# Start of the weight stream, tables, bias and norm rows of an encoder layer on eight cores

### What does this kernel compute?

```
proj = x @ w_in                       # c_h, c_b, c_c, dq, dk, dv, mq, gl
out_a = (c_b * conv3(c_c * c_h)) @ w_conv_out
p = softmax(q1 k1 / 8 + bias) - lam * softmax(q2 k2 / 8 + bias)   # 8 heads, T5 bias by distance
out_b = rms_norm(p @ v) @ w_diff_out
out_c = softmax(mq mk / 16) @ mv @ w_mem_out                      # 256 memory tokens, 4 heads
x = layer_norm(a * x + (ga * out_a + gb * out_b + gc * out_c) @ w_o)
x = layer_norm(a * x + relu(x @ w_mlp1)**2 @ w_mlp2)
```

### What was edited?

- The stream begins with `xT 0` and `dk0 0` in turns, in pieces of 256, 256 and 512 KB, then come `xT 1`, `dk0 1`, then `xo`, then `dq0`. `chunk dk0 0`, `bias`, `chunk dk0 1` lead the order, `dq0`, `gl0`, `gl1` follow. The first `dk0` chunk and later `dk`, `cc`, `ch` chunks go pass by pass: hi x hi waits for `hi` alone, and only the pass that reads the weight's `lo` waits for it.
- The nine tables come as two DMAs (`buckets`, 32 x 584 fp32; `tables`, 128 x 753 fp32), issued when the first piece of `dk0` has landed.
- Each band group is loaded once, to the lower 64 partitions (512 KB); ScalarE copies it to the upper 64 in a new step `band`, behind `split dk1 0` and between `fold mq1` and `split cc1 0`.
- The norms' rows come as 8 rows of 2 KB with 8 rows of a selection matrix (32 KB in all). Four TensorE products over 8 partitions (`ln 0` to `ln 3`, behind `wo 1` and `wo 2`) spread them to 128 partitions, ScalarE copies each from PSUM.

```diff
-FIRST = 3
+FIRST = 2
+PIECES = ((0, 1), (1, 2), (2, KH))
...
 ORDER = """
+chunk dk0 0; split xT 1; split dk0 1; bias 0; bias 1
+chunk dk0 1; xo; kT 0 0; kT 0 1; kT 0 2; kT 0 3; lam
 chunk dq0 0
-chunk dk0 0; xo; bias 0; bias 1
-chunk dq0 1; stage dq0; lam
-chunk gl0 0; split xT 1; fold dq0
+chunk dq0 1; stage dq0
+chunk gl0 0; fold dq0
 chunk gl0 1; stage gl0
-chunk gl1 0; split dk0 1; fold gl0
+chunk gl1 0; fold gl0
 chunk gl1 1; stage gl1
-chunk dk0 1; kT 0 0; kT 0 1; kT 0 2; kT 0 3; fold gl1
-chunk dq1 0; split dk1 0
+chunk dq1 0; fold gl1; split dk1 0; band 0
...
-chunk mq0 0; fold mq1; split cc1 0
+chunk mq0 0; fold mq1; band 1; split cc1 0
...
 chunk wo 0
-chunk wo 1
-chunk wo 2
+chunk wo 1; ln 0; ln 1
+chunk wo 2; ln 2; ln 3
...
-            sp.dma_start(xo_raw[:], xo).then_inc(xo_loaded, 16)
-            for k in range(KH):
-                sp.dma_start(tile(raw[SLOT[0]], k), tile(stream[0], k)).then_inc(tile_ready[0][k], 16)
-            for k in range(KH):
-                for c in (1, 2):
-                    sp.dma_start(tile(raw[SLOT[c]], k), tile(stream[c], k)).then_inc(tile_ready[c][k], 16)
+            for i in range(len(PIECES)):
+                for c in range(FIRST):
+                    sp.dma_start(piece_of(raw[SLOT[c]], i), piece_of(stream[c], i)).then_inc(tile_ready[c][i], 16)
             for c in range(FIRST, len(CHUNKS)):
                 before = SLOT_BEFORE[c]
+                if c == XO_BEFORE:
+                    sp.dma_start(xo_raw[:], xo).then_inc(xo_loaded, 16)
...
-            for dst, src in ((rb, rel_bias), (onehot_sb[:], onehot), (ident[:], identity), (fold[:], fold_rows),
-                             (lam_in[:], lam_p.to_broadcast([P, 4 * DK])), (subln, subln_g), (gate_bias, b_gate),
-                             (taps, conv_w), (pair[:], pairs)):
-                pool.dma_start(dst, src).then_inc(small_loaded, 16)
+            pool.wait_ge(tile_ready[1][0], 16)
+            pool.dma_start(buckets_sb[:], buckets).then_inc(small_loaded, 16)
+            pool.dma_start(tables[:], table).then_inc(small_loaded, 16)
...
-                for comp in range(2):
-                    src = bass.AP(bias_rows.tensor, 4 * group * BIAS_ROW, [[1, T], [BIAS_ROW, 4], [1, S]])
-                    pool.dma_start(band[half_rows(comp)], src).then_inc(band_ready[group], 16)
+                src = bass.AP(bias_rows.tensor, 4 * group * BIAS_ROW, [[1, T], [BIAS_ROW, 4], [1, S]])
+                pool.dma_start(band[half_rows(0)], src).then_inc(band_loaded, 16)
...
-                    pool.wait_ge(part_done, mix_no["mix_mem", 3] + 1)
-                    for j in range(2):
-                        pool.dma_start(ln_sb[half_rows(j)].rearrange("p r d -> p (r d)"),
-                                       ln_rows[j:j + 1].to_broadcast([T, 4 * NB])).then_inc(rows_loaded, 16)
+                    wait_turned(pool, z_folds[-1])
+                    pool.dma_start(ln_in[:], ln_rows).then_inc(ln_loaded, 16)
...
+                elif kind == "band":
+                    act.wait_ge(band_loaded, 16 * (s[1] + 1))
+                    act.activation(band[half_rows(1)], band[half_rows(0)], ACT.Copy).then_inc(band_ready, 1)
+                elif kind == "ln":
+                    wait_turn(act, s)
+                    act.activation(ln_sb[:, s[1], :], bank(s)[:], ACT.Copy).then_inc(bank_free(s), 1)
...
                     if c >= FIRST:
-                        wait_split(pe, name, half)
+                        pe.wait_ge(hi_ready, split_count(name, half))
...
+                    for w_part, x_part in ((w_both[0], xT_hi), (w_both[0], xT_lo), (w_both[1], xT_hi)):
+                        if w_part is w_both[1]:
+                            wait_split(pe, name, half)
...
+                elif kind == "ln":
+                    t = take_bank(s)
+                    pe.wait_ge(ln_loaded, 16)
+                    pe.wait_ge(part_done, mix_no["mix_mem", 3] + 1)
+                    pe.matmul(t[:], ln_in[:, NB + s[1] * P:NB + (s[1] + 1) * P], ln_in[:, 0:NB], start=True,
+                              stop=True).then_inc(turn_done, 1)
```

More of the change, by code:

```diff
@@ L153 @@
 SPLIT_NO = {s: i for i, s in enumerate(SPLITS)}
-CHUNKS = [("dq0", 0), ("xT", 0), ("dk0", 0)] + [
-    s[1:] for s in SCHEDULE if s[0] == "split" or s[0] == "chunk" and s[1:] not in SPLIT_NO][1:]
+CHUNKS = [("xT", 0), ("dk0", 0)] + [
+    s[1:] for s in SCHEDULE if s[0] == "split" or s[0] == "chunk" and s[1:] not in SPLIT_NO]
 CHUNK_NO = {s: i for i, s in enumerate(CHUNKS)}
@@ L158 @@
 W_NO = {s: i for i, s in enumerate(W_CHUNKS)}
+XO_BEFORE = min(CHUNK_NO[s] for s in W_CHUNKS if s[0][:2] in ("dq", "cb", "gl", "mq", "cc", "ch"))
 HI_ORDER = [s for s in SPLITS[1:] if s[0] not in SPECIAL]
@@ L217, with build @@
 FOLD_BLOCKS = [b for b in ACC_BLOCKS if b in FOLDED]
+TABLES = {"ident": P, "fold": T, "pair": 2 * P, "lam": 4 * DK, "gate_bias": 3 * KT, "taps": 3 * KT, "subln": 1}
+PLACE = {n: slice(sum(list(TABLES.values())[:i]), sum(list(TABLES.values())[:i + 1])) for i, n in enumerate(TABLES)}
+TABLE = sum(TABLES.values())
 PART_USE = {"dk0": 0, "dk1": 1, "mix_x": 2, "z": 4, "mix_mem": 5, "rows": 6}
-def build(nc, stream, xo, x_rows, onehot, rel_bias, lam_p, subln_g, b_gate, conv_w, ln_rows, identity, fold_rows,
-          pairs, out, bias_rows):
+def build(nc, stream, xo, x_rows, buckets, table, ln_rows, out, bias_rows):
     with ExitStack() as ctx:
@@ L292, in build @@
         diag = [at(f"diag{i}", R + 42.3125 + i / 4, [P, T], F32) for i in range(2)]
[L293 to L297, removed]
+        tables = at("tables", R + 42.8125, [P, TABLE], F32)
+        small = at("small", R + 45.875, [P, 132], F32)
+        fold_lam = at("fold_lam", R + 46.4375, [P, T], F32)
+        ident, fold, pair, lam_in, gate_bias, taps, subln = (tables[:, PLACE[n]] for n in TABLES)
+        pair = pair.rearrange("p (a b) -> p a b", b=P)
+        taps = taps.rearrange("p (w c) -> p w c", w=3)
+        onehot_sb, rb = buckets_sb[:, HEADS:], buckets_sb[:, 0:HEADS]
         sign = small[:, 0:1]
-        subln = small[:, 1:2]
         eps_col = small[:, 2:3]
@@ L345, in build @@
         bias_stored = sem("bias_stored")
-        band_ready = [sem(f"band_ready{i}") for i in range(2)]
+        band_loaded, band_ready = sem("band_loaded"), sem("band_ready")
         conv_step, y_ready = sem("conv_step"), sem("y_ready")
@@ L360, in wait, with split_count @@
                 eng.wait_ge(s, value)
-        def split_count(name, half, k=KH - 1):
+        def split_count(name, half, piece=len(PIECES) - 1):
             i = SPLIT_NO[name, half]
-            return 2 * k + i + 1 if i < 2 else 2 * (KH - 1) + i + 1
+            return 2 * piece + i + 1 if i < FIRST else 2 * (len(PIECES) - 1) + i + 1
         def wait_split(eng, name, half):
@@ L552, in split_hi @@
                 act.activation(dest, raw[SLOT[c]][:], ACT.Copy).then_inc(hi_ready, 1)
[L554 to L557, removed]
+            for i in range(len(PIECES)):
+                for c in range(FIRST):
+                    act.wait_ge(tile_ready[c][i], 16)
+                    act.activation(piece_of(first_hi[c], i), piece_of(raw[SLOT[c]], i), ACT.Copy).then_inc(hi_ready, 1)
             def staging(name):
@@ L724, in prepare_lambda @@
                 dve.wait_ge(lam_step, 4)
[L725 removed]
+                dve.tensor_scalar(fold_lam[:], fold, sign, None, ALU.mult).then_inc(fold_ready, 1)
             def after_fold(s):
@@ L975, in chunk @@
                         wait(pe, acc_free[b % 2], b // 2)
-                    for k in range(KH):
+                    if kind in ("cc", "ch"):
+                        for i, (x_part, w_part) in enumerate(((x66_hi, w_both[0]), (x66_lo, w_both[0]), (x66_hi, w_both[1]))):
+                            if i == 2:
+                                wait_split(pe, name, half)
+                            for k in range(KH):
+                                mm = pe.matmul(a[0:TH, :], x_part[:, KH * half + k, :], tile(w_part, k),
+                                               start=first and i == 0 and k == 0, stop=last and i == 2 and k == KH - 1)
+                    for k in range(KH if kind not in ("cc", "ch") else 0):
                         kk = KH * half + k
                         start, stop = first and k == 0, last and k == KH - 1
-                        if c == 0:
-                            pe.wait_ge(tile_ready[0][k], 16)
-                        if kind in ("cc", "ch"):
-                            mm = three_pass(a[0:TH, :], (x66_hi[:, kk, :], x66_lo[:, kk, :]), [tile(v, k) for v in w_both],
-                                            start, stop)
-                        elif kind == "dv":
+                        if kind == "dv":
                             for i in range(4):
@@ L1204 @@
             "x_rows": np.ascontiguousarray(by_halves(own[1:T + 1]).reshape(P, NB)),
-            "onehot": onehot_buckets(core),
+            "buckets": np.concatenate([a["rel_bias"], onehot_buckets(core)], axis=1),
```

(3 more changed lines are left out.)

115 lines of the change are left out of this document (68 added, 47 removed).

### Where does the old version spend its time?

One profiled execution on the slowest core, in us unless ns is written; L12 is line 12 of the kernel. 1 busy time (PEld: TensorE's weight loads), 2 busy tenths in 40 slices (PEclk: granted clock), 3 DMA queues, 4 the chain that ended last, 5 costly groups with the idle time before them and its releaser, 6 DMA issues.

```text
span 368.6 us, 4531 instructions; the slowest of 8 cores (353.7 to 368.6 us)
## 1 busy us (share of the span) xinstructions
PE 306.5 (83%) x1892; PEld 186.8 (51%) x1892; DVE 86.4 (23%) x144; ACT 90.5 (25%) x153; POOL 18.1 (5%) x35
## 2 busy tenths in 40 slices
PE   2598299899979997888999997999959986756683
PEld 1384167468646755455776496765525643211121
DVE  0145303533262065344000453000240000000004
ACT  1233202442450164361213563121001111100000
POOL 7000100010003000000400000010000000000000
PEclk9999889899999998789999999999997999999997
DMA  7799999999999699199997499999999999999980
GB/s 188 203 348 350 310 305 325 295 325 282 278 320 348 204 309 365 66 334 333 317 385 307 151 322 341 323 349 234 391 317 339 344 347 342 348 335 342 396 370 30
DMA packets 17747, 111.66 MB, mean 303 GB/s; under 512 B 2152, under 2 KB 2440, under 8 KB 5056
## 3 DMA queue, kind: packets, MB, share of 16 engines
q1 hardware_dynamic: 16560, 107.49, 86.1%
q0 software_dynamic: 1168, 3.89, 4.6%
HBM read 111.09 MB, written 0.28 MB: 302 GB/s over the span
## 4 chain that ended last, share of the span: by engine, by line
PE 59%; DMA 27%; DVE 5%; issue 4%; ACT 3%; SPq 2%; DVEq 0%; ACTq 0%
DMA raw<-stream 27%; PE acc L996 20%; PE part L894 6%; PE part L895 5%; PE part L896 5%; PE part L969 3%; ACT w_hi L552 3%; PE turn L1040 2%; PE acc L894 2%; PE acc L987 2%; PE part L959 2%; PE acc L895 2%; PE acc L896 2%; PE turn L1020 2%; PE turn L894 1%
## 5 line engine op out<-in xcount | busy, mean ns | idle before, releaser
L996 PE MATMUL acc<-raw,xo_raw 128*64 128x256 f32 x384 | 51.4, 414 | 15.5 <-DMA raw<-stream 15.5
L996 PEld LDWEIGHTS acc<-raw,xo_raw 128*64 128x64 f32 x384 | 27.0, 146 | 35.2 <-issue 13.4
L969 PE MATMUL part<-raw,h 128*64 128x512 f32 x128 | 30.8, 604 | 13.4 <-DMA raw<-stream 13.4
L996 PE MATMUL acc<-raw,x 128*64 128x256 f32 x256 | 32.4, 405 | 5.3 <-DMA raw<-stream 5.3
L704 DVE TENSOR_TENSOR w_lo<-raw,w_hi 128x2048 fp32r<-128x2048 f32 x11 | 25.2, 2292 | 28.9 <-ACT w_hi L552 28.8
L894 PE MATMUL part<-xT_hi,w_hi 128*128 128x512 f32 x64 | 26.2, 409 | 4.3 <-DVE w_lo L709 4.3
L996 PEld LDWEIGHTS acc<-raw,x 128*64 128x64 f32 x256 | 18.4, 145 | 17.4 <-DMA raw<-stream 7.4
L969 PEld LDWEIGHTS part<-raw,h 128*64 128x64 f32 x128 | 7.8, 136 | 35.3 <-DMA raw<-stream 26.1
L895 PE MATMUL part<-xT_lo,w_hi 128*128 128x512 f32 x64 | 25.6, 401 | 0.0
L896 PE MATMUL part<-xT_hi,w_lo 128*128 128x512 f32 x64 | 25.5, 398 | 0.0
L552 ACT ACTIVATE w_hi<-raw 128x2048 fp32r<-128x2048 f32 x11 | 20.9, 1904 | 11.6 <-PE acc L896 7.3
(11 more groups left out here) (162 smaller groups left out, 387.1 us busy)
## 6 DMA issues: line engine op xcount, KB each, us to landing
raw<-stream SPq DMA_DIRECT2D x98, 1024.0 KB, 19.4
raw<-stream SPq DMA_DIRECT2D x12, 256.0 KB, 9.9
band<-bias_rows POOLq DMA_DIRECT2D x4, 512.0 KB, 14.1
ln_sb<-ln_rows POOLq DMA_DIRECT2D x2, 512.0 KB, 13.6
raw<-stream SPq DMA_DIRECT2D x2, 512.0 KB, 28.0
xo_raw<-xo SPq DMA_DIRECT2D x1, 264.0 KB, 2.8
rows<-x_rows POOLq DMA_DIRECT2D x1, 256.0 KB, 8.1
out<-rows SPq DMA_DIRECT2D x2, 128.0 KB, 1.7
```

The costliest lines, as they stand in the source:

```text
L969: mm = pe.matmul(dst[half_rows(j), :], lhs[:, 2 * half + k, :], tile(w, 2 * k + j), start=half == 0 and k == 0, stop=half == n - 1 and k == 1)
L996: mm = pe.matmul(a[half_rows(j), 0:NH], lhs, w[:, k * NB + j * NH:k * NB + (j + 1) * NH], start=start, stop=stop)
```

### What were the times without the change?

| what | value |
|---|---|
| median of 3 runs | 372.0 us (370.65 to 372.72) |
| the profiled execution | 370.64 us |
| its span on the slowest core (core 4) | 368.6 us |
| spans of the 8 cores | 353.7 to 368.6 us |
| TensorE busy | 306.5 us, 83% |
| VectorE, ScalarE, GpSimd busy | 86.4, 90.5, 18.1 us |
| DMA moved | 111.66 MB, mean 303 GB/s |

### What was expected?

Stream bounds the front, TensorE up to the last DMA dent, the stream behind it. Front 12.6 + passes 4.0 - band copy 1.9 + norm rows 4.6 = 19.3 us off 372.0: 352.7 us, within 348.0 to 361.0.

### Faster or slower?

Faster: a run takes 4.6% less time than it did.

The changed kernel takes 355.34 us, the median of 4 runs (352.67 to 355.71), against 371.62 (370.65 to 372.72) before. The ratio is 0.954, with a 95% interval of 0.947 to 0.960. The profiled execution took 352.67 us, its span on the slowest core (core 2) is 350.6 us. The forecast was 352.7 us within 348.0 to 361.0: the gain is 16.3 us where 19.3 stood, and 18.0 between the two profiled executions.

What follows compares the result with a forecast made beforehand.

Steps and rivals of the forecast that it cites:

- The mechanism: Whole kernel: stream late at the front, TensorE holds the stream in the dents, stream is the bound behind the last dent.
- Front: Up to gl3 1: 6.5 us buffer slack plus 3.8 and 2.3 of stream gain, 12.6 us faster, bounds 8.8 and 15.8.
- The start: First 15 us of the stream: fewer small pieces and table DMAs give back 3.8 us.
- Half a band: Front: 0.52 MB less of band 0 on the software queue saves the stream 2.3 us.
- Passes: ch0 1 and ch1 1: TensorE begins with hi alone, saving two waits, 4.0 us, bounds 0 and 4.1.
- Band copy 1: Ahead of split cc1 0: ScalarE's copy delays scores 4 and scores 5, 1.9 us slower, bounds 0 and 3.6.
- Norm rows: Behind the last dent: 1.05 MB less at the software queue's price, 4.6 us faster, lower bound 3.1.
- The spreading products: Stage around wo: four products cost TensorE 1.9 us, hidden, with TensorE catching up with the stream some five chunks later.
- The tables: Front: issued some 5 us later, needed by bias at 19.3 us, no cost while they come within 13 us.
- rival (3): Front: tables starve behind the stream and stop TensorE at bias; slower than before if they land behind 52 us; chance 0.04.
- Dents: DMA idle places, 16.3 us before: they cover TensorE's gain of 14.7 us, leaving some 8 us in all.
- the marks set for "wrong": bias waiting for tables; DMA share 0.7 in first 15 us; TensorE idle over 2 us each before gl2 or gl3.

Runs made afterwards that it cites:

- e4: Changed kernel, but TensorE waits for lo before it begins a chunk, as before; 0.965 of the kernel before.
- e6: Changed kernel with the copy of band 1 moved ahead of chunk dk1 1; 0.948 of the kernel before.
- e8: Changed kernel with the second dk0 key chunk put back behind gl1; 0.979 of the kernel before.
- e12: e6 with the split of cc1 1 moved behind turn_p 5 and diag 7, that of ch1 0 behind turn_p 6; 350.2 us, 0.931 of before.
- e2: Changed kernel with the norm rows as before: 1 MB by two repeating GpSimd DMAs, no spreading products; 0.965 of the kernel before.
- e3: Changed kernel with the norm rows as one 1 MB transfer in SyncE's queue, distinct rows, ahead of up1 0; 0.957 of the kernel before.
- e9: Changed kernel with the tables as eight small DMAs at the start, without the wait; 0.955 of the kernel before.
- e10: Changed kernel with the third 512 KB piece of both first chunks cut into two of 256 KB; 0.953 of the kernel before.
- e5: Changed kernel with both band halves loaded again and no ScalarE copies; 0.958 of the kernel before.
- e1: The changed kernel unedited, run again for comparison; 358.3 us, 0.950 of the kernel before.
- e7: e6 with diag 7 ahead of the split of ch1 0 and the split of cc1 1 behind scores 6; 0.947 of the kernel before.
- e11: e2 with the norm rows read by GpSimd from a tensor holding each row 64 times, none read twice; 0.964 of the kernel before.

### Why was the prediction right, and where it was off?

**The mechanism** held: the stream late up to `gl2`, then TensorE up to the last dent, the stream behind it. A cost ahead of the last dent came out at `mk0 0` and again at the end (e4: 5.4 and 5.5; e6: 1.8 and 1.9; e8: 9.4 and 9.6; e12: 8.4 and 7.3), one behind it in the tail alone (e2, e3).

**Front, 12.6 us forecast.** On the slowest cores it is 12.8, on the mean of eight 9.8. This is the term of the sum that was mis-sized, and what it missed by is most of the 3 us between 19.3 and 16.3: on the means the gain is 9.8 up to `gl3 1`, 2.2 from there to `mk0 0` (forecast 4.0 - 1.9 = 2.1) and 4.5 in the tail (4.6), 16.5 together. I had read it from core 4, the latest of the eight before at `gl3 1` (80.7, with the mean at 76.8). That the two slowest cores give 12.8, so near to 12.6, is luck. Its parts were off both ways. The start was put at 3.8 us; 0.27 MB more in the first 15 us are 0.8 us, and e9 and e10 find no clear gain in tables and pieces, and neither goes back all the way to the old start. Half a band was put at 2.3 us; e5 moves `gl3 1` by 3.0 (against e6) to 3.4 (against e1). And it isn't two gains added up: e8 shows that without the early key chunk next to nothing of the stream's gain reaches TensorE. The sum also left out the clock at the front: before, TensorE lost 4.7 us to it up to `gl3 1` on the mean, after 2.1.

**Passes, 4.0 us.** e4 has 4.1 of waits at the two places on its slowest core (3.2 more idle time on the mean) and 5.4 in all; the bound of 4.1 was too low, since it left out the clock, which I had allowed for only with the band copy.

**Band copy 1, +1.9 us.** Shown: 1.97 more wait ahead of `scores 5`, and 1.8 at `mk0 0` in e6.

**Norm rows, 4.6 us.** The tail is 4.5 us shorter on the mean of the cores (147.2 to 142.7), and undoing it costs 6.1 in e2. The size came out, but the sum of its causes isn't known: e3 has the bytes alone at 2.9, near the 3.1 by the stream's rate. The Trainium skill (DMA: Bandwidth & Descriptors, Where 436 GB/s comes from) puts the limit of HBM at about 358 GB/s for a core, by which 1.05 MB are 2.9 us (estimate). e3 agrees with it; for the transfer that was removed the measurement is 4.5 to 6.1, and it decides.

**The spreading products** cost 3.8 us, not 1.9, and the catch-up came at `down 3`, ten chunks behind `up4` instead of five. The cover held, as forecast. **The tables** landed 8.9 and 11.7 us after their issue at 6.2 and 6.8, by 18.5, ahead of `bias` at 20.45: rival (3) did not come about, with 2 us to spare.

**Dents**: 12.2 us are left on the slowest core, 10.2 on the mean (12.4 before), and 8 were forecast. The forecast had let TensorE gain 14.7 us at that place and it gained 12.0, so 2.7 us of the dents stayed unfilled; that fits the 10.2, but no run tests it by itself. Of the marks set for "wrong", one came true in part: the first 7 us have a DMA share of 0.65 as before, though the first 15 have 0.83. The waits for the stream ahead of `gl2` are 1.15 and 0.24 us and there is none ahead of `gl3`, so that mark stayed off; the one of 2.82 us stands ahead of `dq1 1`. The stream was the bound at `gl2`, as the sum had taken it.

### What carries over to other kernels?

Where a kernel streams its weights, a chunk with much work per byte belongs at the head of the stream: e8's one chunk, moved back, costs 9.6 us of the mean span, where the whole change gained 17.1. For each part of a change ask on which side of the last idle place of the DMA engines it lies; ahead of it only the engine that is late counts, behind it every byte does. A wait of 2 us on TensorE can cost more than its 2 us, as the clock can fall behind it (5.4 for two waits in e4): follow what stands ahead of the releaser in its in-order queue until the wait is gone and not only moved (e7 against e12).

### What was not expected of the hardware?

In the first 15 us the cores of a pair share unequally. Windows of 0 to 15 us of the changed kernel on cores 0 to 3, the last number is GB/s:

```profile
0.00:15.00 15.00, 8.81 (x26) 7.02 (x27) 5.22 (x6) 5.92 (x7) 3.34 (x10) 1.00 0.83 263
...
0.00:15.00 15.00, 7.17 (x24) 5.49 (x24) 3.98 (x5) 5.62 (x7) 3.34 (x10) 1.00 0.81 201
...
0.00:15.00 15.00, 8.42 (x25) 6.78 (x26) 4.71 (x6) 5.92 (x7) 3.34 (x10) 1.00 0.83 200
...
0.00:15.00 15.00, 8.90 (x28) 7.16 (x29) 5.22 (x6) 5.92 (x7) 3.34 (x10) 1.00 0.84 271
```

One core of each pair has 263 to 271 GB/s and the other 200 to 204 (cores 4 to 7: 203, 270, 204, 269), with the same DMA share. In the first 5 us all eight have 127 to 136; from 10 to 15 us the one has 375 to 387 and the other 241 to 244. From 15 to 61 us all eight have 336 to 340. In e1 to e12 it is the same: one core of each pair has 245 to 271 GB/s in the first 15 us and the other 183 to 204, and of the 52 pairs of all these executions the faster starter ends first in 48. Why one is served first, or whether one merely begins earlier than the other, no run shows, as each core's times count from its own start. The kernel ends with its slowest core, so what the start gives to one of a pair is no gain. The Trainium skill (DMA: Bandwidth & Descriptors, Measured) says that with both cores of an HBM domain streaming each gets roughly half; the stretch from 15 us on agrees, the first 15 us do not. And 1 MB on GpSimd's queue with repeated rows costs the stream 6.1 us (e2), on SyncE's with distinct rows 2.9 (e3), and on GpSimd's with distinct rows 3.5 in the profile and 5.0 by the timed runs (e11).
